# Regrouped opening, a corner of C zeroed after the exponential, and merged triangle masks in B

## The edit

In the opening, `a_begin` takes six units, four of Q, K and V, and `a_group` projects all six for one token group; `a_rest` is gone. The norm of the next group (`norm_fin`) is put in after a named unit: after the fourth for group 0, after the second for groups 1 and 2. The loads of x for groups 1 to 3 wait for the last of the eight wada blocks, and no longer for blocks 4, 5 and 6. In C the matmuls with mask4 are gone; a VectorE memset writes zeros over the 64 keys by 64 queries of both heads in PT after the exponential. In B the step of two diagonal key blocks takes them in the other order, so that their triangles lie side by side, and one matmul for each head adds a trimask of 256 columns. The lines that load and allocate mask4, and that size trimask, are not shown.

```diff
@@ -658,6 +656,10 @@
             else:
                 act(PTF[:, pp * 1024:(pp + 1) * 1024].rearrange("p (h t) -> p h t", h=2)[:, :, 0:w],
                     PSA[:, base * GS:(base + 2) * GS].rearrange("p (h t) -> p h t", h=2)[:, :, 0:w], AF.Exp, regs, ptr)
+            if st.get("zero") is not None:
+                a = st["zero"]
+                v = PTF[:, pp * 1024:(pp + 1) * 1024].rearrange("p (h t) -> p h t", h=2)[0:64, :, a:a + 64]
+                P.op("dve", lambda e, v=v: e.memset(v, 0.0), writes=ptr)
             run_pend()
             if i == 0:
                 emit_pv()
...
@@ -689,27 +691,25 @@
     def a_begin(l):
         old = setbufs[1] + flat(mg) + flat(at)
         switch_bufs(old, abufs)
-        pro = [(c,) + w3(l * 30 + c, c > 0) for c in range(4)]
+        pro = [(c,) + w3(l * 30 + c, c > 0) for c in range(6)]
         return pro
 
     def dbank():
         return 4 + next_rot("db", 4)
 
-    def a_group(pro, g):
+    def a_group(pro, g, at=None, then=None):
         for (c, wv3, wb) in pro:
             bi = dbank()
-            drain(proj_fm(wv3, wb, g, bi))
-            ts(QA[:, c, sl(g)], PS[bi][:, :], 0.125, ALU.mult, [psb[bi]], [qab[c][g]])
-
-    def a_rest(l):
-        wv3, wb = w3(l * 30 + 4)
-        for g in range(NG):
-            bi = dbank()
-            drain(proj_fm(wv3, wb, g, bi))
-            copy("dve", KA[:, sl(g)], PS[bi][:, :], [psb[bi]], [kab[g]])
-        wv3, wb = w3(l * 30 + 5)
-        for t4 in range(4):
-            drain(proj_v(wv3, wb, t4, VA, vab, dbank()))
+            if c < 5:
+                drain(proj_fm(wv3, wb, g, bi))
+                if c < 4:
+                    ts(QA[:, c, sl(g)], PS[bi][:, :], 0.125, ALU.mult, [psb[bi]], [qab[c][g]])
+                else:
+                    copy("dve", KA[:, sl(g)], PS[bi][:, :], [psb[bi]], [kab[g]])
+            else:
+                drain(proj_v(wv3, wb, g, VA, vab, bi))
+            if c == at:
+                then()
 
     def a_steps(l):
         steps = []
...
@@ -841,10 +841,14 @@
             ob = OB2
             started = []
 
+            d = [4 * g + r for r in range(4)]
+            f = [4 * g - 4 + r for r in range(4)]
+
             def fin(ob=ob, g=g):
                 return fin_two(ob, OT[k_out][:, p, sl(g)], [ot[k_out][p][g]])
 
             def add(kts, last=False):
+                zero = None
                 qk, bias, pv, pr = [], [], [], [vonb[s]]
                 qr = [cb] + ([qb[s][0][g], qb[s][1][g]] + augb[s] if is_b else [qb[s][0][g], biascb[s]])
                 off = 0
...
@@ -859,8 +863,10 @@
                     if is_b:
                         for hh in range(2):
                             qk.append((hh, off, off + w, QK[s][2 + hh][:, tl(j)], QK[s][hh][:, qs], fresh))
-                            if k0 == 0:
-                                qk.append((hh, off, off + 128, identb[:, :], trimask[:, :], False))
+                        if k0 == 0 and j != d[3] or len(kts) == 1 and k0 == 0:
+                            n = 256 if len(kts) == 2 else 128
+                            for hh in range(2):
+                                qk.append((hh, off + 128 - n, off + 128, identb[:, :], trimask[:, 0:n], False))
                         qr += [qb[s][2][j // 4], qb[s][3][j // 4]]
                     else:
                         nb = max(0, min(k1, 1) - k0 + 1)
...
@@ -868,8 +874,8 @@
                             if nb:
                                 bias.append((hh, off, off + nb * 128, identb[:, :],
                                              BIASC[:, s, hh * 256 + k0 * 128:hh * 256 + (k0 + nb) * 128]))
-                            if k1 == 4:
-                                bias.append((hh, off + w - 128, off + w, identb[:, :], mask4[:, :]))
+                            if k1 == 4 and hh == 0:
+                                zero = off + w - 64
                             rows = HS[hh]
                             qk.append((hh, off, off + w, QK[s][2][rows, tl(j)], QK[s][0][rows, qs]))
                         qr.append(qb[s][2][j // 4])
...
@@ -884,14 +890,12 @@
                     for it in every:
                         qk.append(it + (it[0] not in seen,))
                         seen.add(it[0])
-                steps.append(dict(w=off, qk=qk, qr=qr, pv=pv, pr=pr, ob=ob, fin=fin if last else None))
-            d = [4 * g + r for r in range(4)]
-            f = [4 * g - 4 + r for r in range(4)]
+                steps.append(dict(w=off, qk=qk, qr=qr, pv=pv, pr=pr, ob=ob, fin=fin if last else None, zero=zero))
             if is_b or g == 0:
                 for j in range(4 * g):
                     add([j])
                 add([d[0]])
-                add([d[1], d[3]])
+                add([d[3], d[1]])
                 add([d[2]], True)
             else:
                 add([d[0]])
...
@@ -1022,12 +1026,13 @@
     sq = norm_sq(0, "act")
     for jb in range(8):
         ada_block(0, jb)
-        if jb in (4, 5, 6):
+        if jb == 2:
+            norm_rs(0, sq)
+        if jb == 7:
             after = Buf()
             after.last_write = wsb[jb % NS].last_write
-            xload(jb - 3, x_d, [after])
-        if jb == 2:
-            norm_rs(0, sq)
+            for g in range(1, NG):
+                xload(g, x_d, [after])
     mixv = lambda l: (gsc[:, l, 0:8], modT[:, l, 0:8], [modp[l][0]])
     ffnv = lambda l: (gsc[:, l, 8:16], modT[:, l, 24:32], [modp[l][2]])
     pro = a_begin(0)
...
@@ -1035,15 +1040,13 @@
     for g in range(NG):
         if g + 1 < NG:
             sq = norm_sq(g + 1)
-        a_group(pro, g)
-        if g + 1 < NG:
-            norm_fin(g + 1, sq, *mixv(0), pool=True)
+        a_group(pro, g, 3 if g == 0 else 1 if g + 1 < NG else None,
+                lambda g=g, sq=sq: norm_fin(g + 1, sq, *mixv(0), pool=True))
     set_begin(0, True, setbufs[0] + flat(mg) + flat(at))
     const_vecs()
     switch_bufs(flat([xtg(g) for g in range(1, NG)]), flat(ot))
 
     for l in range(nl):
-        a_rest(l)
         run_steps(a_steps(l), a_filler(l), 104)
         seq = [(True, p) for p in range(4)] + [(False, p) for p in range(4)]
         for i, (is_b, p) in enumerate(seq):
...
@@ -1118,7 +1121,7 @@
     identb = np.eye(128).astype(bf)
     s = np.arange(128)[:, None]
     q = np.arange(128)[None, :]
-    trimask = np.where(s > q, NEG, 0.0).astype(bf)
+    trimask = np.tile(np.where(s > q, NEG, 0.0), (1, 2)).astype(bf)
     slopes = 2.0 ** (-(np.arange(1, 9)))
     alibi = np.zeros((128, 2, 8, 128), np.float32)
     for kind in range(2):
```

More of the change, by code:

```diff
@@ L257, in build @@
     identb_d = din("identb", [128, 128], BF16)
-    trimask_d = din("trimask", [128, 128], BF16)
+    trimask_d = din("trimask", [128, 256], BF16)
     alibi_d = din("alibi", [128, 2 * 8 * 128], BF16)
     mask0_d = din("mask0", [128, 256], BF16)
-    mask4_d = din("mask4", [128, 128], BF16)
     augc_d = din("augc", [6, S], BF16)
@@ L284, in build @@
     identb = sb("identb", [128, 128], BF16)
-    trimask = sb("trimask", [128, 128], BF16)
+    trimask = sb("trimask", [128, 256], BF16)
     alibi = sb("alibi", [128, 2, 8, 128], BF16)
     mask0 = sb("mask0", [128, 256], BF16)
-    mask4 = sb("mask4", [128, 128], BF16)
     onesb = sb("onesb", [128, 128], BF16)
@@ L428, in build @@
         (alibi[:, :, :, :].rearrange("p a h q -> p (a h q)"), alibi_d[:, :]),
-        (mask0[:, :], mask0_d[:, :]), (mask4[:, :], mask4_d[:, :]),
+        (mask0[:, :], mask0_d[:, :]),
     ])
@@ L1130, in _const_tables @@
     mask0[:, 0:128] = np.where((s >= 64) & (q < 64), NEG, 0.0)
-    mask4 = np.where((s < 64) & (q >= 64), NEG, 0.0)
     augc = np.concatenate([-np.ones((3, S), np.float32), np.ones((3, S), np.float32)], 0)
     return dict(identb=identb, trimask=trimask, alibi=alibi.reshape(128, -1).astype(bf),
-                mask0=mask0.astype(bf), mask4=mask4.astype(bf), augc=augc.astype(bf))
+                mask0=mask0.astype(bf), augc=augc.astype(bf))
 def _prep_shared(inp):
```

## What the kernel has to compute

```python
for l in range(DEPTH):
    mod = silu(c) @ w_ada[l] + b_ada[l]
    sh_m, sc_m, g_m, sh_f, sc_f, g_f = split(mod, 6)
    h = modulate(rms_norm(x, norm_mix_g[l]), sh_m, sc_m)
    x = x + g_m * hybrid_mixer(h, ...)
    h = modulate(rms_norm(x, norm_ffn_g[l]), sh_f, sc_f)
    x = x + g_f * swiglu(h, ...)
return rms_norm(x, final_norm_g)
...
# hybrid_mixer: one projection of h feeds three attentions; a gated sum of their outputs is projected
#  A: 8 query heads over 2 key heads, own 64-token chunk and the 2 before, ALiBi bias, a sink per head
#  B: 8 heads, causal per token, bias = cumulated log of a forget gate
#  C: 8 heads, own chunk and the 8 before it, learned bias clipped at distance 128
```

## Where the time went without the edit

| | |
|---|---|
| median of 3 runs | 2719.64 us |
| profiled execution, its own time | 2718.48 us |
| its span, slowest core (cores: 2708.0 to 2716.9) | 2716.9 us |
| granted TensorE clock, mean of a core | 0.978 to 0.988 |
| TensorE busy | 2549.0 us, 94% |
| VectorE busy | 1086.1 us, 40% |
| ScalarE busy | 1034.1 us, 38% |
| GpSimd busy | 279.8 us, 10% |
| chain that ended last: TensorE | 87% of the span |
| matmuls with mask4 or trimask | 192 and 256 |
| TensorE busy from 0 to 60 us / from 470 to 570 us | 7.92 us / 100.00 us |
| granted clock from 80 to 90 us / from 470 to 570 us | 0.54 / 1.00 |

### Profiler output for the unedited kernel

How to read it: one execution, slowest core, us unless ns; L and a number is a source line. 1 busy time by engine, 2 the same in 40 slices (tenths; PEclk the granted TensorE clock), 3 DMA queues, 4 the chain that set the end, 5 groups by cost and what they waited for, 6 DMA issues and landing times.

```text
span 2716.9 us, 41388 instructions; the slowest of 8 cores (2708.0 to 2716.9 us)
## 1 busy us (share of the span) xinstructions
PE 2549.0 (94%) x15104; PEld 1231.6 (45%) x15104; DVE 1086.1 (40%) x1615; ACT 1034.1 (38%) x1390; POOL 279.8 (10%) x342
## 2 busy tenths in 40 slices
PE   1788999999999999999989899999899999999998
PEld 0234555654444444444434355556444444444443
DVE  1454343444444613223254443344444462232326
ACT  2356767663222610110143676766522243101012
POOL 2401000000001210000130100000000020000002
PEclk7799999999999999999999999999999999999999
DMA  9022232211224353343441010121122243222213
GB/s 220 12 39 43 47 51 37 60 24 24 47 36 97 74 94 62 63 70 55 70 141 25 16 17 17 21 60 28 22 35 36 41 117 62 39 39 39 40 31 125
DMA packets 66517, 148.02 MB, mean 54 GB/s; under 512 B 6592, under 2 KB 19456, under 8 KB 64272
## 3 DMA queue, kind: packets, MB, share of 16 engines
q0 software_dynamic: 55712, 99.76, 23.1%
q1 hardware_dynamic: 10608, 45.61, 4.7%
HBM read 228.12 MB, written 16.97 MB: 90 GB/s over the span
## 4 chain that ended last, share of the span: by engine, by line
PE 87%; DVE 3%; issue 3%; ACT 3%; DMA 3%; DVEq 0%; POOL 0%; ACTq 0%; POOLq 0%
PE ps L380 71%; PE ps L378 16%; DMA sb_WS<-wada 2%; DVE sb_OS L409 1%; ACT sb_PT L390 1%; ACT sb_RD L390 1%; DVE sb_TMPF L399 1%; ACT sb_HT L390 1%; DVE sb_XT L399 0%; DMA sb_WS<-win 0%; DVE sb_W L403 0%; DVE sb_RD L394 0%; DVE sb_W L409 0%; ACT sb_TMPF L390 0%; DMA sb_WS<-wfi 0%
## 5 line engine op out<-in xcount | busy, mean ns | idle before, releaser
L380 PE MATMUL ps<-sb_HT,sb_WS 128*128 128x512 bf16 (+1 forms) x5760 | 1339.2, 383 | 47.6 <-ACT sb_HT L390 19.5
L380 PEld LDWEIGHTS ps<-sb_HT,sb_WS 128*128 128x128 bf16 (+1 forms) x5760 | 550.3, 98 | 724.9 <-issue 102.0
L390 ACT ACTIVATE sb_TMPF<-ps 128x512 f32<-128x512 f32 x388 | 231.2, 597 | 1141.7 <-PE ps L380 1139.9
L390 ACT ACTIVATE sb_PT<-ps 128x1024 bf16<-128x1024 f32 (+1 forms) x494 | 483.9, 986 | 327.1 <-PE ps L378 324.2
L380 PE MATMUL ps<-sb_W,sb_WS 128*128 128x512 bf16 x1920 | 418.0, 379 | 0.8 <-DVE sb_W L394 0.7
L378 PE MATMUL ps<-sb_PT,sb_W 128*128 128x512 bf16 (+4 forms) x1212 | 283.7, 339 | 47.4 <-DVE sb_OS L409 21.1
L394 DVE TENSOR_TENSOR sb_W<-ps,sb_TMPF 128x512 bf16<-128x512 f32 x176 | 121.4, 692 | 483.3 <-PE ps L380 471.0
L380 PEld LDWEIGHTS ps<-sb_W,sb_WS 128*128 128x128 bf16 x1920 | 187.5, 98 | 226.8 <-issue 1.8
L378 PE MATMUL ps<-sb_W 128*128 128x512 bf16 (+7 forms) x1212 | 256.3, 338 | 0.0
L399 DVE SCALAR_TENSOR_TENSOR sb_XT<-ps,sb_modT,sb_XT 128x512 f32<-128x512 f32 x256 | 186.5, 749 | 154.3 <-PE ps L380 154.0
L409 DVE CAST sb_W<-ps 128x512 bf16<-128x512 f32 (+1 forms) x176 | 121.5, 691 | 263.4 <-PE ps L380 253.9
(11 more groups left out here) (57 smaller groups left out, 1220.2 us busy)
## 6 DMA issues: line engine op xcount, KB each, us to landing
sb_WS<-wada POOLq DMA_DIRECT2D x48, 512.0 KB, 8.2
sb_WS<-wfi POOLq DMA_DIRECT2D x44, 512.0 KB, 5.9
sb_WS<-wmg POOLq DMA_DIRECT2D x48, 384.0 KB, 5.0
sb_XT<-x SPq DMA_DIRECT2D x8, 2048.0 KB, 17.9
sb_WS<-win POOLq DMA_DIRECT2D x60, 256.0 KB, 3.7
sb_WS<-wfo POOLq DMA_DIRECT2D x24, 512.0 KB, 5.7
xs<-sb_XT SPq DMA_DIRECT2D x4, 2048.0 KB, 6.9
sb_XT<-xs SPq DMA_DIRECT2D x4, 2048.0 KB, 16.7
```

The lines of the kernel that those rows point to most:

```text
L380: r = e.matmul(o, lhsT=l, rhs=rr, start=st, stop=sp)
L390: return P.op("act", lambda e, o=out, i=in_, f=func, kw=kw: e.activation(out=o, in_=i, func=f, **kw), reads=reads, writes=writes)
```

## On the chip

The edit saved 0.99% of the run time.

The changed kernel takes 2693.78 us (median), the kernel before 2719.64 us. The ratio is 0.9901, with a 95% interval of 0.9883 to 0.9919: 26 us, or 1%, faster. That is within 2%, inside the forecast range and at its upper edge; the forecast gain was 49 us. Executions in which one die ran at a lower clock are left out of this comparison and of all that follow, so a kernel's time is that of its undisturbed runs.

A forecast was written before the change was run, and what follows sets the result against it. The opening was taken as bound by conditioning-weight transfers, then each token group's norm, and C by busy TensorE. Gains of 35 (opening), 14 (C) and 3 (B) less 3 (forget gate load) made 49, so 2671 us, range 2656 to 2694.

The forecast's parts named there:

- Conditioning weights sooner: Opening: with x held back, the last conditioning weight block lands at likely 44 us, not 56.47; 12 us gained.
- Norms hidden under the K and V units: Opening, last weight block to first attention step: K and V units run under the norms; 64 us instead of 87, 23 gained.
- The late load of the forget gate's weights: The load for the forget gate now comes late and may cost 3 us.
- Merged triangles in B: B: 64 narrow mask matmuls go into wide ones, saving 0.05 us each, 3 us gained.
- 192 masks at 0.07 to 0.105 us: C: 192 mask matmuls go, each saving 0.07 to 0.105 us of busy TensorE; 13 to 20, say 14 us gained.
- Memsets that end before TensorE comes back: C: the memsets follow the exponential and end before TensorE returns to it, so they were given no cost.
- The named way to no change: Late x loads land together, losing most of the opening's gain, and memsets delay C's evictions, losing the masks' gain: 2722 us.

## Afterwards

### Why the prediction was right in direction and too large in size

The main cause of the measured 26 us is the opening: the first attention step comes 29.7 us sooner (mean of the cores). C's new way of masking takes about 6 us of it back: with C's masks put back as matmuls, and the rest of the change kept, the kernel took 2688.0 us against 2693.8. The intervals of their ratios to the kernel before overlap; it is C's own stretches and the merges' starts behind them, 5.5 us shorter together, that show it. The forecast was a gain of 49 us, 35 of them in the opening and 14 in C; the time came out 0.2 us inside the upper end of the range, so that it lies inside is luck.

- **Conditioning weights sooner, 12 us: right.** The forecast was that holding back x lets the last weight block land at about 44 us instead of 56.5. It had landed at 42.2 us, and the late loads alone, in the old kernel, bring the first exponential forward by 13.9 us. The Trainium skill, page "DMA: Bandwidth & Descriptors", section "Issuing engines are not separate DMA queues", says that transfers run on the same 16 DMA engines and interleave whichever engine started them. The trace agrees: with x loaded early the last block, issued from another engine's queue, was there only at 59.9 us, and with x held back at 42.2.
- **Norms hidden under the K and V units, 23 us: mechanism right, size too large.** The forecast let K and V units run under the norms of the token groups. Regrouping alone, with the loads of x where they were, brought 16.5 us. TensorE's waits for the norm fell from 19.5 to 5.4 us, but from the last weight block to the first attention step it took 71.2 us (113.4 - 42.2), where 64 were forecast. 6.8 us of that are waits for the K and V weights themselves, which the sum had at nothing: they are needed sooner now, and come through the same transfers as the x that was held back. With the same regrouping and x loaded early TensorE did not wait for these weights.
- **The late load of the forget gate's weights, a cost of 3 us: did not show.** The stage of A was no longer than before (77.8 us on the slowest core in both; 77.8 and 76.8 as the mean of the cores).
- **Merged triangles in B, 3 us: wrong.** B of layer 0 took 241.1 us before and 241.3 after; its second to fourth pair of heads, each with eight mask matmuls fewer, took 0.02 us less each. Two masks of 128 columns and one of 256 are the same columns: two of 128 start 0.056 us apart and the wide ones 0.109, so there was next to nothing to save. B of layer 1 took 235.5 us before and 233.8 after, but there the cores of one execution differ by more than 4 us in either kernel, so that no gain can be read from it.
- **192 masks at 0.07 to 0.105 us, 14 us: the step that failed first.** The forecast was that each mask matmul of C that goes saves so much. A mask costs 0.053 us: leaving out masks and memsets altogether, a pair of heads of C with filler falls from 40.80 to 39.52 us for 24 masks. The price was read from the 0.21 us between the first mask and the first score matmul; but in the changed kernel the bias pair alone needs 0.31 us to the same score matmul, for 0.22 us of columns (two matmuls that start 0.109 us apart). About 0.1 us of that distance belongs to the change from 128-row to 64-row weights and stays when the masks go; mask to mask it was 0.056 us. The Trainium skill, page "TensorE: Matmul & The Clock Gate", section "Wait — 56ns, not 53.3ns?", gives 55.6 ns from one matmul of 128 columns to the next at the full clock. The trace agrees: 0.056 us from mask to mask, and 0.053 by what disappears with one.
- **Memsets that end before TensorE comes back: the step that failed most.** The forecast gave the memsets no cost. This holds only roughly where filler stands between a step's scores and its product (memsets cost 0.53 us a pair there), and not in the last pair of each layer, which has no filler. There TensorE waited 7.9 us in 8 waits for a memset of 0.17 us: it stands between the exponential and the product, adds 0.32 us to that path, and stands in VectorE's order behind the normalising products of the group before. The pair took 31 us instead of 28, and the merge behind it (the gated sum of the three attentions) began at a granted clock of 0.66 to 0.83, depending on the core, which cost 2 us more. With masks in the last pairs and memsets in the others the kernel took 2679.1 and 2680.9 us.
- **The named way to no change** (the three late loads of x landing together, and the memsets delaying C's evictions) came true in its second half only, and through the products, not the evictions: the waits of the last pair are put down to the memset. The loads of x landed one after the other, at 57.1, 63.8 and 70.9 us.

### What to carry to other kernels

The price of an instruction in a pipelined stream is the distance that disappears with it, so read the same neighbours in a place where it is absent before multiplying by its count: here half of the distance belonged to the switch that followed. Moving work from a busy engine to an idle one pays only where the chain between producer and consumer has slack; ask it stage by stage, and above all of the last stage, where the filler has run out, and look at the other instructions in the idle engine's queue. In an opening bound by transfers, order the loads by what their consumers gate: the same bytes in another order brought 13 us. The changed kernel goes on to wait 6.8 us for K and V weights that stand beside the loads of x; holding x back behind these too was not tried.

### What the runs showed of the hardware that was not expected

A chain of short waits cost twice here: behind the last pair of C, in which TensorE kept waiting, the next 10 us ran at a granted clock of 0.66 instead of 1.00 (part of them at 1.2 GHz) on the slowest core, and the merge's first sigmoid came 2.0 us later in layer 0 and 1.7 in layer 1 (means of the cores). Leaving out the masks and the memsets, which shortens the pair itself, still left that start 0.95 and 1.67 us late in the two layers, while masks in those pairs, 24 small matmuls more in each, kept it at 5.86 us. Those delays are means of two kinds of cores: without masks and memsets, four of the eight cores in layer 0 and seven in layer 1 ran the next 10 us at 0.66 and took 7.75 to 7.79 us, and the others at 1.00 and took 5.86 to 5.90. Why the clock falls on some cores and not on others there is not shown. The sum of TensorE's waits in the pair does not decide it: in layer 0 it was 6.9 to 7.9 us on the cores where the clock fell and 7.1 to 8.0 on those where it stayed.

The step from 128-row to 64-row weights costs about 0.096 us. In the trace of the kernel before, two masks of 128 columns start 0.056 us apart (median of 72), but a mask and the score matmul of 64 rows behind it 0.152 us (median of 24); two bias matmuls of 256 columns start 0.109 us apart (median of 96), but a bias matmul and the score matmul behind it 0.205 us (median of 32). The gap is the same whether a mask stands before it or a bias. What in TensorE takes this time is not shown.
